# A residual kept multiplied by the newest root, and closing squares summed by TensorE

## What was changed

The residual isn't divided after a closing norm any more. With r the root of a closing norm, VectorE makes `x * r + y * gain`, which is r times the new residual; the next products run on that, and the opening norm's scale absorbs r, with r squared times 1e-6 in the place of the epsilon. Later, among the products, x is multiplied by 1/r again ("settled"). ScalarE multiplies six of the eight pairs of y by the gain ahead of the root. The folded sum of pairs 0 to 5 and the squares of pairs 6 and 7 are summed by TensorE in one accumulation; the last piece of the closing chunk goes bank by bank, so that its first two banks are finished early; the opening norm's sum moves behind chunk 0, with the mean taken out of its bank by VectorE. In the first two narrow chunks the pieces alternate between the chunks, and their weights are loaded in that order. The same boundary code serves all three boundaries.

```diff
@@ residual and closing norm, VectorE
-            def fold_post(norm):
-                for q in (6, 7):
-                    ...
-                    tt(square_sum[:, :, :], square_sum[:, :, :], squares[:, q % 2, :, :], ALU.add
-                       ).then_inc(vector_step, steps.one())
-                dve.wait_ge(vector_step, steps.all())
-                tt(square_sum[:, 0, :], square_sum[:, 0, :], square_sum[:, 1, :], ALU.add).then_inc(post_folded, 1)
+            def make_floor(post):
+                stt(pre_scale[:, :], root[:, :], 1e-6, root[:, :], ALU.mult, ALU.mult).then_inc(floor_ready, 1)
+            def take_mean(norm):
+                dve.wait_ge(floor_ready, PRE[norm])
+                dve.wait_ge(stat_summed, norm + 1)
+                stt(pre_scale[:, :], ps[:, 7, 0:T], 1 / D, pre_scale[:, :], ALU.mult, ALU.add).then_inc(mean_ready, 1)
+            def make_pre_scale(norm):
+                dve.wait_ge(root_ready, norm + 1)
+                nc.vector.reciprocal(pre_scale[:, :], pre_scale[:, :]).then_inc(pre_scaled, 1)
+                dve.wait_ge(pre_scaled, PRE[norm])
+            def settle_pair(norm, q):
+                dve.wait_ge(squares_ready, 8 * SUMMED[norm] + q + 1)
+                tt(x[:, 2 * q:2 * q + 2, :], x[:, 2 * q:2 * q + 2, :], bcast(scale[:, :]), ALU.mult
+                   ).then_inc(x_settled, 1)
+            def weigh(k, tiles):
+                tt(x[:, k:k + tiles, :], x[:, k:k + tiles, :], bcast(root[:, :], tiles), ALU.mult
+                   ).then_inc(x_weighed, tiles)
+            def add_y(post, y, gain, k, tiles):
+                dve.wait_ge(x_weighed, 16 * POST[post] + k + tiles)
+                if k < 2 * GAINED:
+                    dve.wait_ge(y_gained, 2 * GAINED * POST[post] + k + tiles)
+                    tt(x[:, k:k + tiles, :], x[:, k:k + tiles, :], y[:, k:k + tiles, :], ALU.add
+                       ).then_inc(x_ready, tiles)
+                else:
+                    for t in range(k, k + tiles):
+                        stt(x[:, t, :], y[:, t, :], P(gain, t), x[:, t, :], ALU.mult, ALU.add).then_inc(x_ready, 1)
...
             def pre_pair(norm, gain, q):
-                dve.wait_ge(norm_hi, 2 * (8 * PRE[norm] + q + 1))
                 for k in range(2 * q, 2 * q + 2):
-                    last = low_half(h_split[:, k, T:2 * T], x[:, k, :], P(gain, k), h_split[:, k, 0:T])
-                last.then_inc(h_ready, 1)
+                    dve.wait_ge(norm_hi, 16 * PRE[norm] + k + 1)
+                    low_half(h_split[:, k, T:2 * T], x[:, k, :], P(gain, k), h_split[:, k, 0:T]).then_inc(h_ready, 1)
...
             def post_and_pre(post, y, post_gain, pre, pre_gain, next_piece):
-                fold_post(post)
-                make_scale(post)
-                scale_pair(y, 0)
+                split(Step(next_piece + 3))
+                at_least(dve, x_settled, 8 * POST[post])
+                dve.wait_ge(root_ready, post + 1)
+                for k in range(2):
+                    weigh(k, 1)
+                    add_y(post, y, post_gain, k, 1)
                 for q in range(8):
-                    add_pair(y, post_gain, q, before=0)
+                    pre_pair(pre, pre_gain, q)
                     if q < 7:
-                        scale_pair(y, q + 1)
+                        weigh(2 * q + 2, 2)
+                        add_y(post, y, post_gain, 2 * q + 2, 2)
                     if q in BOUNDARY_SPLITS:
                         split(Step(next_piece + BOUNDARY_SPLITS[q]))
-                    pre_pair(pre, pre_gain, q)
+                make_floor(post)
...
-        BOUNDARY_SPLITS = {1: 3, 3: 4, 4: 5, 5: 6, 6: 7}
+        BOUNDARY_SPLITS = {3: 4, 4: 5, 5: 6, 6: 7}
+        GAINED = 6
@@ up chunks after a boundary, VectorE (the scale of the closing norm comes later, for settle_pair)
+                    if skip and p == 9:
+                        take_mean(N_PREF1)
                     if p >= skip:
                         split(Step(up1[g] + p, i, 16))
-                    if skip and p == 9:
-                        make_scale(N_PREF1, pre_scale)
+                    if skip and p == 11:
+                        make_pre_scale(N_PREF1)
+                    elif skip and p == 15:
+                        make_scale(N_POST1)
@@ out_product, VectorE
+                    if settled is not None and 10 <= n < 26 and n % 2 == 0:
+                        settle_pair(settled, (n - 10) // 2)
@@ TensorE
-                    if need is not None and (k % 2 == 0 or kn == 1):
-                        ready, value = need(k)
-                        pe.wait_ge(ready, value)
+                    awaited = need(k) if need is not None else None
+                    if awaited is not None:
+                        pe.wait_ge(*awaited)
...
+            def piece_by_bank(n, p, banks, rhs, pieces, mean=None, closing=False):
+                slot = n.slot(SPLIT_SLOTS)
+                pe.wait_ge(lo_ready, n.value(LO_CREDIT + 1))
+                for t, bank in enumerate(banks):
+                    if bank == 7 and mean is not None:
+                        pe.wait_ge(mean_ready, mean)
+                    for kk in range(2):
+                        ...
+                    if closing and t == 1:
+                        last.then_inc(half_summed, 1)
+                last.then_inc(piece_used, 1)
+            def closing_chunk(norm, n, q, bank, rhs, pieces=8):
+                pe.wait_ge(pair_combined, q.value(PAIR_CREDIT - 2))
+                for p in range(pieces - 1):
+                    piece(n.plus(p), p, 2, range(bank, bank + 4), rhs, pieces)
+                total = ps[:, NORM_BANK.get(norm, 7), 0:T]
+                pe.wait_ge(squares_added, ADDED_BEFORE[norm] + 6)
+                nc.tensor.matmul(total, ones, square_sum[:, 0, :], start=True, stop=False)
+                piece_by_bank(n.plus(pieces - 1), pieces - 1, range(bank, bank + 4), rhs, pieces, closing=True)
+                for r in range(2):
+                    pe.wait_ge(squares_ready, 8 * SUMMED[norm] + 6 + r + 1)
+                    for t in range(2):
+                        last = nc.tensor.matmul(total, ones, squares[:, r, t, :], start=False, stop=(r + t == 2))
+                last.then_inc(stat_summed, 1)
+            def chunk_after_sum(norm, n, q, bank, rhs):
+                sum_norm(norm)
+                pe.wait_ge(pair_combined, q.value(PAIR_CREDIT - 2))
+                piece_by_bank(n, 0, range(bank, bank + 4), rhs, 8, mean=PRE[norm])
+                for p in range(1, 8):
+                    piece(n.plus(p), p, 2, range(bank, bank + 4), rhs, 8)
...
-        FIRST_TWO = [(n // 2 % 2, n // 4 * 2 + n % 2) for n in range(8)]
+        FIRST_TWO = [(n % 2, n // 2) for n in range(8)]
                 for n, (c, p) in enumerate(FIRST_TWO):
-                    if n == 6:
+                    if n == 7:
...
                         sum_norm(norm)
...
-            wide_chunk(Step(M1), Step(qup1[0]), 0, h_split, need=h_need(N_PREF1), between=last_piece_sum(N_PREF1))
-            pe.wait_ge(root_ready, N_PREF1 + 1)
-            wide_chunk(Step(M1 + 8), Step(qup1[0] + 2), 4, h_split)
+            wide_chunk(Step(M1), Step(qup1[0]), 0, h_split, need=h_need(N_PREF1))
+            chunk_after_sum(N_PREF1, Step(M1 + 8), Step(qup1[0] + 2), 4, h_split)
@@ ScalarE
+            def take_pre_root(norm):
+                act.wait_ge(mean_ready, PRE[norm])
+                nc.scalar.activation(pre_scale[:, :], pre_scale[:, :], ACT.Sqrt).then_inc(root_ready, 1)
+            def load_table(norm):
+                at_least(act, scale_ready, ROOTS[norm])
+                nc.scalar.activation(root[:, 0:1], ones[:, 0:1], ACT.Sqrt).then_inc(table_loaded, 1)
+                act.wait_ge(table_loaded, POST[norm] + 1)
+            def gain_pair(norm, q, y):
+                ...
+                act.wait_ge(squares_ready, 8 * SUMMED[norm] + q + 1)
+                for k in range(2 * q, 2 * q + 2):
+                    nc.scalar.activation(y[:, k, :], y[:, k, :], ACT.Copy, scale=P(gain, k)).then_inc(y_gained, 1)
             def post_and_pre(post, pre, gain, next_piece):
+                split(Step(next_piece + 3))
                 take_root(post, D)
@@ the end, VectorE (ScalarE gains pairs 6 and 7 around the root)
             last_chunk(qM2 + 16 * 3 + 8, 3, y)
-            fold_post(N_POSTF2)
+            dve.wait_ge(x_settled, 24)
             make_scale(N_POSTF2)
...
-                add_pair(y, "norm_ffn_post_2", q, before=int(q < 7))
+                finish_pair(q)
```

More of the change, by code:

```diff
@@ L243, in build @@
         x_loaded = [sem(f"x_loaded{i}") for i in range(4)]
-        first_loaded = sem("first_loaded")
+        pair_loaded = [sem(f"pair_loaded{i}") for i in range(RAW_SLOTS)]
         gains_loaded, small_loaded, pos_loaded, forget_loaded, stored = (
@@ L632, in first_two @@
                         sum_norm(norm)
-                    piece(Step(first + n), p, 4, (2 * c, 2 * c + 1), h_split, 4, need)
```

(70 more changed lines are left out.)

172 lines of the change are left out of this document (101 added, 71 removed).

## The computation

```python
def rms_norm(x, g):
    y = xf * lax.rsqrt(jnp.mean(xf * xf, axis=-1, keepdims=True) + RMS_EPS)
    return (y * g).astype(x.dtype)

# first block and second block, in outline
x = x + rms_norm(mixer(rms_norm(x, norm_mix_pre)) @ w_out, norm_mix_post)
hn = rms_norm(x, norm_ffn_pre)
x = x + rms_norm(act(hn @ w_up) @ w_down, norm_ffn_post)
```

## Baseline

| | before |
|---|---|
| time, median of 3 (lowest to highest) | 2625.86 us (2623.24 to 2626.62) |
| span of the profiled execution | 2616.1 us |
| TensorE busy | 2494.4 us, 95% |
| VectorE busy | 1810.0 us, 69% |
| ScalarE busy | 1303.3 us, 50% |
| split of a weight piece on VectorE, mean | 1240 ns |
| granted TensorE clock, mean over the span | 0.980 of full speed |

### Profiler output for the unedited kernel

The page is one execution under the profiler, slowest core; times in us unless marked ns, Lnnn a source line. Parts: engine busy times, 40 slices in busy tenths (PEclk is TensorE's granted clock), DMA queues, the critical chain, the costliest instruction groups (busy, mean ns, idle before and its releaser), DMA issues.

```text
span 2616.1 us, 36506 instructions
## 1 busy us (share of the span) xinstructions
PE 2494.4 (95%) x14056; PEld 2162.0 (83%) x14056; DVE 1810.0 (69%) x2215; ACT 1303.3 (50%) x1661; POOL 133.8 (5%) x103
## 2 busy tenths in 40 slices
PE   7979979999999999879999999999799999999996
PEld 6768868888888888768888888888688888888885
DVE  6998577764777577688778766665775565665665
ACT  5555445554555455455555454444544444444442
POOL 1341010000000000010000000000100000000002
PEclk9999989999999999989999999999899999999998
DMA  7544535555555555535555555655455555555552
GB/s 247 159 129 161 193 127 180 191 180 190 184 185 190 186 188 192 177 97 172 166 166 172 171 177 184 190 179 193 129 177 193 183 188 194 190 193 189 185 188 80
DMA packets 304247, 458.88 MB, mean 175 GB/s; under 512 B 11280, under 2 KB 152848, under 8 KB 304144
## 3 DMA queue, kind: packets, MB, share of 16 engines
q1 hardware_dynamic: 304000, 457.39, 53.1%
q10 hardware_dynamic: 144, 0.13, 0.0%
HBM read 455.39 MB, written 2.10 MB: 175 GB/s over the span
## 4 chain that ended last, share of the span: by engine, by line
PE 86%; DVE 11%; ACT 1%; issue 1%; DMA 0%; POOL 0%; SPq 0%; DVEq 0%; ACTq 0%
PE ps L593 56%; PE ps L595 28%; DVE w_lo L1403 3%; DVE conv_b L1406 2%; DVE h_split L1406 1%; DVE x L1406 1%; DVE y L1403 1%; DMA x<-xT 0%; PE ps L617 0%; ACT w_hi L849 0%; DVE scale L1436 0%; PE ps L733 0%; DVE square_sum L1403 0%; ACT h_split L885 0%; PE ps L747 0%
## 5 line engine op out<-in xcount | busy, mean ns | idle before, releaser
L593 PE MATMUL ps<-h_split,w_hi 128*128 128x512 f32 x4400 | 1574.2, 402 | 75.3 <-DVE w_lo L1403 39.1
L1403 DVE TENSOR_TENSOR w_lo<-raw,w_hi 128x1024 fp32r<-128x1024 f32 x862 | 1066.4, 1240 | 749.9 <-ACT w_hi L849 746.9
L849 ACT ACTIVATE w_hi<-raw 128x1024 fp32r<-128x1024 f32 x862 | 910.2, 1058 | 1007.6 <-PE ps L595 1006.6
L595 PE MATMUL ps<-h_split,w_lo 128*128 128x256 f32 x4400 | 1239.0, 282 | 0.0
L593 PEld LDWEIGHTS ps<-h_split,w_hi 128*128 128x128 f32 x4400 | 836.6, 190 | 285.8 <-DVE w_lo L1403 42.0
L595 PEld LDWEIGHTS ps<-h_split,w_lo 128*128 128x128 f32 x4400 | 840.5, 191 | 0.3
L593 PE MATMUL ps<-act_split,w_hi 128*128 128x512 f32 x2240 | 784.5, 396 | 4.3 <-issue 2.1
L595 PE MATMUL ps<-act_split,w_lo 128*128 128x256 f32 x2240 | 624.4, 279 | 0.0
L593 PEld LDWEIGHTS ps<-act_split,w_hi 128*128 128x128 f32 x2240 | 420.8, 188 | 105.3 <-issue 3.6
L595 PEld LDWEIGHTS ps<-act_split,w_lo 128*128 128x128 f32 x2240 | 422.1, 188 | 0.1
L856 ACT ACTIVATE low<-ps 128x512 f32<-128x512 f32 x226 | 130.6, 580 | 15.0 <-PE ps L595 15.0
(11 more groups left out here) (214 smaller groups left out, 1063.0 us busy)
## 6 DMA issues: line engine op xcount, KB each, us to landing
raw<-w_up SPq DMA_DIRECT2D x152, 1024.0 KB, 5.0
raw<-w_in SPq DMA_DIRECT2D x121, 1024.0 KB, 5.1
raw<-w_down SPq DMA_DIRECT2D x108, 1024.0 KB, 5.1
raw<-w_out SPq DMA_DIRECT2D x32, 1024.0 KB, 5.1
raw<-w_branch_m SPq DMA_DIRECT2D x8, 1024.0 KB, 5.5
raw<-w_branch_a SPq DMA_DIRECT2D x8, 1024.0 KB, 5.5
x<-xT SPq DMA_DIRECT2D x4, 512.0 KB, 9.4
raw<-w_in SPq DMA_DIRECT2D x4, 512.0 KB, 7.4
```

Source lines behind the costliest of these rows:

```text
L593: nc.tensor.matmul(ps[:, bank, :], w_hi[:, slot, cols], rhs[:, k, :], start=(k == 0), stop=False)
L595: last = nc.tensor.matmul(ps[:, bank, T:2 * T], w_lo[:, slot, cols], rhs[:, k, 0:T], start=False, stop=(k == pieces * kn - 1))
L849: nc.scalar.activation(w_hi[:, n.slot(SPLIT_SLOTS), :], raw[:, slot, half:half + 1024], ACT.Copy).then_inc(hi_ready, 1)
L1403: return nc.vector.tensor_tensor(out, a, b, op)
```

## Timing with the edit

Change in run time: -0.93%.

The changed kernel takes 2594.19 us (median of 7 runs, 2592.72 to 2603.22) beside 2625.3 us for the kernel before in the same comparison (2610.39 to 2633.4). The medians lie 31.1 us apart. Over all these runs the ratio is 0.9907, 95% interval 0.9881 to 0.9932: faster by 24 us, with an interval of 18 to 31 us. The spans of the two profiled executions differ by 2616.1 - 2590.3 = 25.8 us.

A forecast was written before the change was run, and what follows sets the result against it. TensorE was taken to bound the kernel almost everywhere, but to wait for VectorE at three boundaries. 21 us there, about 3 at the end and perhaps 2 at the start sum to 26 us: 2600 us, range 2588 to 2614.

The forecast's parts named there:

- What bounds the boundaries: At the three boundaries, TensorE has nothing to multiply until VectorE has rebuilt the residual; 35.9 us waited for input halves.
- The root 1 us earlier: At each boundary, the closing norm's root was put 1 us earlier, ahead of VectorE's stream of residual and halves.
- The shorter stream, 2.4 us: At each boundary, VectorE's stream loses one split and sums six pairs with one 512-wide operation for two: 2.4 of 30 us.
- the way to a slower kernel: VectorE stalls on ScalarE's high halves and settling delays mixer splits, giving about 2634 us; chance of slower 0.05.
- The sum moved behind chunk 0: The second norm's sum leaves chunk 0; its last piece no longer waits 2.3 us for GpSimd, plus part of 1.2.
- About 7 us a boundary: Together the boundary savings were put at about 7 us each, 21 us for three.
- the stream's earlier start: At each boundary, VectorE's stream of residual and halves starts about 2.8 us earlier, 1.75 of it from the reciprocal.
- Start and end: Kernel start: perhaps 2 us from taking both chunks through each quarter of x; end: about 3 us from earlier squares and ScalarE's gains.

## Review

### Why the prediction was right, and where a step of it missed

The forecast was 2600 us within 2588 to 2614, faster, from a sum of 26 us; measured were 2594.19 us, and a span shorter by 25.8 us. The sum held, but in part by luck: one of its terms came to nothing, others were larger than forecast, and some of the gain was lost again later.

**What bounds the boundaries.** The prediction took it that VectorE's stream of residual and low halves sets their length, so that what stands ahead of it counts in full. That held: with the reciprocal alone put back in front of the stream, the first boundary (from the last closing product to the first product of chunk 1) grew from 38.11 to 39.92 us, by 1.81 for an operation of 1.75.

**The main cause** is that boundary chain, shorter at both ends: the three boundaries and what follows them to the end of the last product give 6.8 + 4.2 + 8.1 = 19.1 of the 25.8 us. With the opening norm's sum put back into chunk 0, the residual behind a reciprocal, VectorE's folds and gains, the late split and the late first banks all together, the first boundary took 45.25 us again, of 46.91 before the change and 38.11 after. At the first boundary VectorE's stream starts 3.46 us earlier, and its end is followed by chunk 1 after 2.16 us instead of 7.74. The largest single part is the move of the sum: put back alone, 3.35 us at the first boundary and 3.4 at the third.

**The root 1 us earlier** was too little at the first boundary: it started 3.24 us behind the products instead of 5.31. Of these 2.07 us the early first banks gave 1.24, since with VectorE's folds put back alone the root still came after 4.07 us. The products that replaced the folds (four more, where the prediction counted three) gave 0.83 us, and only 0.44 reached the end of the boundary, as the split that was set ahead of the root then held up the stream. With the reciprocal gone too, the stream started 3.46 us earlier, where 2.8 were forecast.

**The shorter stream, 2.4 us,** is the step that failed. The prediction counted one split and some cheaper additions as removed from VectorE's stream of some 30 us; the stream took 31.57 us before and 31.81 after. With VectorE's gains and the split's old place put back together, the boundary grew by only 0.07 us. By the rows, taking the split out of the stream did save most of its 1.2 us. But one addition of 512 elements for two of 256 saved 0.19 us of work a pair (0.69 for 0.88), while ScalarE's high halves then started later, with a wait of 0.58 us for 0.18. The two were put back only together, so the share of each isn't shown by a run.

That VectorE waits for ScalarE's halves is what the prediction named as the way to a slower kernel; here it ate one term and not the gain. GpSimd's sums hold the stream up as well: a multiplication or addition of 512 that meets one takes 1.6 to 1.8 us instead of 0.69. With GpSimd's sums cut to 16 of 256 tokens, which makes the output wrong, the boundary fell to 31.80 us, so 6.3 us of it are that contention, and the change did not touch it.

**The sum moved behind chunk 0** was put at 2.3 us of waiting for GpSimd and a part of 1.2 us. It is worth 3.35 us alone. The term that was missing is the clock: after waiting for the sum (2.31 us at the first boundary before, 3.35 with the sum put back) TensorE's clock fell to the lower of its two levels, 1.2 instead of 2.4 GHz, and chunk 0's last piece took 4.5 us; in the changed kernel the granted clock stayed at 1.00 from 335 to 378 us, and the piece took 2.9. Another 2.2 us, which the prediction did not have, came from GpSimd's folded sum, which ended 2.80 us behind VectorE's stream before and ends 0.60 behind it now. They stay with the sum put back alone, and 1.66 us of gain stay with all parts undone, where the folded sum still ends 1.5 us earlier than before the change.

**About 7 us a boundary** is less than the prediction's own terms for it: 2.8 for the stream's earlier start, 2.4 for the shorter stream and 2.3 for the wait for GpSimd make 7.5, and a part of 1.2 was to be added. It came out as 8.8 at the first, by rows, but from its closing products to those of the second only 6.8 were left. The prediction said that what the change adds falls where TensorE sets the pace. For the multiplications that divide the residual again this held: the middle of the second feed-forward holds eight of them and took 606.9 us before and after. It does not hold for ScalarE's gains: in the last chunk of the first feed-forward TensorE waits 2.5 us for a combined pair (1.7 before) and 0.4 for a split, and the last part ahead of the second boundary takes 50.4 us for 47.9, or 48.3 with VectorE's gains put back. The root behind it starts only 0.77 us earlier than before (5.87 us behind the products for 6.64), and after 3.97 us with these gains put back.

At the second boundary, up to the end of the second mixer, 4.2 us were gained. The 2.3 us for GpSimd did not exist there: before the change TensorE waited for GpSimd's sum of an opening norm at the first and the third boundary only, 4.6 us in two waits, while the prediction counted three. Behind it, in the first part of the mixer, TensorE now waits 4.1 us for splits, for 1.4 before. This last part is read from the waits; no run isolated it.

**Start and end.** The end was put at 3 us and gave 3.1, of which TensorE's sums are 1.3. The start was put at 2 us, to be had from shorter waits for split weights, and gave 3.6 up to the first closing norm; that stretch differed from 334 to 337 us between kernels with the same start, so this term is known to some 1.5 us. The waits don't show it: in the first 60 us they add up to 17.0 us for 16.6, as TensorE now waits for `val_b` and for GpSimd's sum instead of splits. What the rows show is the clock: from 20 to 30 us it was granted 0.91 and 0.75 before, and 1.00 after. No run isolated this part.

**What stays open.** The early first banks were undone only together with the rest, so their own part is read from the root's time and not from a run. Why GpSimd's folded sum ends earlier is read from the order of the rows alone: VectorE now adds y to the last pair ahead of a split that stood before it.

### What to carry to other kernels

Where a chain over several engines sets a stretch, price every operation by its place in it: what stands ahead of the stream counted in full (1.81 us for a reciprocal of 1.75), while wider additions inside it saved nothing by the rows, since the next engine then started later. Look at which two engines run at the same moment before replacing an operation of one of them by a wider one; here GpSimd's sums cost the boundary 6.3 us, more than any part of the change gained. And a wait of TensorE can cost more than the delay itself: of the 3.35 us for the sum's place, 1.6 were products at the lower clock behind the wait.

### What was not expected of the hardware

TensorE's clock. Windows of the kernel before and then of the changed one, around the last piece of chunk 0 (stretch and length; busy time and instructions of PE, PEld, DVE, ACT, POOL; granted clock; DMA share; GB/s):

```profile
381.40:386.00 4.60, 4.60 (x19) 3.93 (x18) 3.67 (x3) 1.42 (x2) 0.00 (x0) 0.63 0.56 191
```

```profile
366.00:373.40 7.40, 5.99 (x34) 4.80 (x32) 7.33 (x9) 4.27 (x6) 2.92 (x3) 1.00 0.35 105
```

The first shows the piece behind the wait for GpSimd, the second the same piece without it. The page TensorE: Matmul & The Clock Gate of the Trainium skill (Part 1, "What's actually happening") has a gate that leaves the clock at either 2.4 or 1.2 GHz. The trace agrees as far as it goes: the mean of 0.63 is a mix, with neighbouring products 0.64 us apart in the piece and 0.35 us apart behind it. The lower clock at the front of chunk 0 cost nothing: with VectorE's folds put back, the first products ran at that clock too, and the boundary grew by only 0.44 us, as much as VectorE's stream started later (4.58 us behind the products for 4.14), so the stream was still the slower of the two.

Two paces of the same products. The middle of the second feed-forward, 218 weight pieces from VectorE's 633rd to its 851st split, took 606.9 us in four profiled executions (the kernel before, the changed one, the one with the reciprocal put back, the one with all parts undone) and 618.5 us in the four others, with TensorE busy throughout and a granted clock of 1.00. TensorE's groups there, for the changed kernel and then for the one with the sum put back into chunk 0 (count, then busy us, mean ns, idle):

```profile
L609 PE MATMUL ps<-act_split,w_hi 128*128 128x512 f32 x1016 | 352.4, 391 | 0.0
```

```profile
L609 PE MATMUL ps<-act_split,w_hi 128*128 128x512 f32 x1016 | 359.2, 399 | 0.0
```

The 11.6 us follow no edit: what was put back in the experiments lies outside that stretch, and the eight multiplications that the change adds there stand in kernels of both groups. The four runs of the kernel with GpSimd's sums cut short lie in two groups as far apart (2571.66 and 2571.83, 2583.51 and 2583.61 us). The middle of the first feed-forward, from the 120th split to the 351st, scatters as well, from 644.1 to 649.0 us in the eight profiled executions. What sets the pace was not tried. It is why the parts above are read from stretches of the timeline and not from whole times.
